# Hybrid decoder step: the value pages of the cache move from SyncE's queue to GpSimd's queue

## The chip, the cores and the metric

The kernel runs on one core of a Trainium2 chip. A core has five engines that each work through a program of their own: TensorE (PE in the profile), VectorE (DVE), ScalarE (ACT), GpSimd (POOL) and SyncE (SP). They meet only through semaphores. Any of SP, ACT and POOL can issue a DMA, and all DMAs are carried by the same 16 DMA engines of the core. The profile counts the DMAs of SP and ACT in a queue named q1 (and q10), which it calls hardware, and those of POOL in a queue named q0, which it calls software. The metric is the device time of one execution in microseconds (us); lower is better.

## What is computed

One inference step of one decoder layer, for a prompt of 256 tokens and for 8 decode requests of 4 new tokens each, with shared weights. The change concerns the attention of the decode requests to the cached past of 2048 tokens, 16 pages of 128 tokens for each request, which lie scattered in a pool of pages:

```python
def moba_sample(q, k, v, cache_k, cache_v, page_table):
    ...
        page_sums = cache_k.astype(jnp.float32).sum(axis=1)
        means = page_sums[page_table[:, :nbf * ppb]].reshape(DB, nbf, ppb, H, dh).sum(axis=2) / MOBA_BLOCK
        idx, valid = moba_select(qh, means, nbf)
        ...
        sel_k = cache_k[pages, offs, h_ix]
        sel_v = cache_v[pages, offs, h_ix]
        o = moba_attend(qh, q_pos, own_k, own_v, own_pos, sel_k, sel_v, sel_pos, valid)
```

Each head picks the three blocks of 256 past tokens whose mean key fits its query best and attends to them and to the new tokens. The kernel loads all 16 key pages and all 16 value pages of each request and masks what was not picked. Around this stand an input projection, a gated linear attention (GLA), an output projection, an expert layer that gathers rows of two large tables, and a last gated projection.

## The kernel before

The program runs through these stages, each a stretch of the span: the input projection for part of the columns (to about 220 us), the eight decode requests (about 220 to 710 us), GLA and the prompt's attention, the output projection, and from about 1040 us the expert layer, whose gathers keep the DMA engines full.

In the stage of the requests, `request(b)` on TensorE does the following in this order: a projection tile of GLA in halves (`gla_tile`, line L852), the scores of the key groups 1, 2 and 3 of the next request between those halves (`pages_scores`, L805; four pages in a group), small matmuls for the block choice, the transposition of the probabilities (`turn`), and then `values` (L868). `values` goes through the 16 value pages of the request in eight pairs. After pair 3 it does the first key group of the request after the next (`early`), then pairs 4 and 5, then the second half of the third `gla_tile`, then pairs 6 and 7, and a last small matmul (L873). In this document V0 to V7 are those pairs.

Two rings of buffers limit how far loads run ahead. Keys have room for two groups of four pages (tile `big`), values for four pairs of pages, in buffers that are left over elsewhere: V0 and V4 lie in `wring`, V1 and V5 in `states`, V2 and V6 in `big`, V3 and V7 in `big` and `subk`. So V4 can only be loaded when V0 has been used. TensorE says so by semaphores: `k_free` after each key group, `v_free` after each pair, `gproj_free` after each projection tile. The loads raise `k_in`, `v_in` and `gproj_in`, on which TensorE waits.

SyncE issues all these loads in one order that is written out by hand in `request_loads(b)`. Since it works through its program in order, a wait for one buffer also holds back what stands behind it. A page's number is read from the page table first (`value_load`; TENSOR_LOAD in the rows), then its DMA of 512 KB (128 rows of 4 KB) is issued. GpSimd has nothing to do in this stage: it sets a tile of ones at the start and then waits for `sot_mm`, at the end of the requests, to load and store the GLA states.

Of the kernel before, what the change touches and what calls it, by code (L numbers as in the profile page):

```python
# [18 lines left out]
DB, TQ = 8, 4  # L19
# [3 lines left out]
NPG = PAST // PAGE  # L23
# [17 lines left out]
NMO = 24  # L41
GT3 = (NIN - NMO) // DB
NOUT, NPQ, NPLE = 16, 8, 16
SLOTS = 4
# [8 lines left out]
NCONST = 12  # L53
# [27 lines left out]
def program(nc, A, O):  # L81
    ctx = ExitStack()
    with ctx:
        def sb(name, shape, dt=F32):
            return ctx.enter_context(nc.sbuf_tensor(name, shape, dt))

        def sem(name):
            return ctx.enter_context(nc.semaphore(name))
# [17 lines left out]
        pages = sb("pages", [1, DB * NPG], I32)  # L106
# [11 lines left out]
        vring = ([wring[:, SLOTS - 1, j * 1024:(j + 1) * 1024] for j in range(2)] + [states[:, j, :] for j in (1, 2)] +  # L118
                 [vnat[:, t, 0:1024] for t in range(3)] + [subk[:, :, :].rearrange("p h k -> p (h k)")])
# [123 lines left out]
        def sems(text):  # L243
            return [sem(n) for n in text.split()]

        subk_in = sem("subk_in")
        const_in, x_again, late_in, ple_in = sems("const_in x_again late_in ple_in")
# [4 lines left out]
        w_slots_free = sem("w_slots_free")  # L252
# [5 lines left out]
        vt_done, vt_out = sems("vt_done vt_out")  # L258
# [10 lines left out]
        v_in = [sem(f"v_in{i}") for i in range(4)]  # L269
        k_free, v_free = sems("k_free v_free")  # L270
# [20 lines left out]
        NG = NPG // 4  # L291
        W_OUT, W_PQ = NMO // SLOTS, (NMO + NOUT) // SLOTS
        n_pages = A["kT"].shape[0]
# [12 lines left out]
        def then_plain(eng):  # L306


            eng.sem_inc(waits_over, 1)

        @block.sync
        def _(sp):
# [15 lines left out]
            def k_pages(b, *groups):  # L328
                for g in groups:
                    sp.wait_ge(k_free, b * NG + g + 1)  # L330
                    for pg in range(4):
                        page = sp.value_load(pages[0:1, bass.ds(b * NPG + g * 4 + pg, 1)], min_val=0, max_val=n_pages - 1)
                        sp.dma_start(kring[:, (g % 2) * 4 + pg, :, :].rearrange("p h k -> p (h k)"),
                                     A["kT"][bass.ds(page, 1), :, :].rearrange("a p c -> p (a c)")).then_inc(k_in[g % 2], 16)

            def v_pages(b, *pairs):
                for g in pairs:
                    sp.wait_ge(v_free, b * 2 * NG + g + 1)
                    for pg in range(2):
                        page = sp.value_load(pages[0:1, bass.ds(b * NPG + g * 2 + pg, 1)], min_val=0, max_val=n_pages - 1)  # L340
                        sp.dma_start(vring[(g % 4) * 2 + pg],
                                     A["v"][bass.ds(page, 1), :, :].rearrange("a p c -> p (a c)")).then_inc(v_in[g % 4], 16)

            def gla_weights(b, j):
                sp.wait_ge(gproj_free, b * GT3 + j + 1)
                sp.dma_start(wring[:, j, 0:WT], A["w_in"][bass.ds(b * GT3 + j, 1), :, :]
                             .rearrange("a p w -> p (a w)")).then_inc(gproj_in[j], 16)
# [23 lines left out]

            def request_loads(b, following=True, second=True):

                v_pages(b, 0)
                v_pages(b, 1)
                if following:
                    k_pages(b + 1, 3)
                    gla_weights(b + 1, 0)
                v_pages(b, 2)
                v_pages(b, 3)  # L380
                if second:
                    k_pages(b + 2, 0)
                    k_pages(b + 2, 1)
                if following:
                    gla_weights(b + 1, 1)
                v_pages(b, 4)
                v_pages(b, 5)
                if second:
                    k_pages(b + 2, 2)
                v_pages(b, 6)  # L390
                v_pages(b, 7)
                if following:
                    gla_weights(b + 1, 2)

            with sp.Fori(0, DB - 2) as b:
                request_loads(b)
# [44 lines left out]
        @block.gpsimd  # L441
        def _(pool):
            pool.memset(ones[:, :], 1.0).then_inc(ones_set, 1)

            def state_load(b, par):
                pool.dma_start(gstate[par], A["s0"][bass.ds(b, 1), :, :].rearrange("a p c -> p (a c)")).then_inc(state_in[par], 16)  # L446

            def state_store(b, par):
                pool.wait_ge(state_new, b + 1)
                then_plain(pool)  # L450
                pool.dma_start(O["s_new"][bass.ds(b, 1), :, :].rearrange("a p c -> p (a c)"), gstate[par]).then_inc(state_out, 16)
                pool.wait_ge(state_out, (b + 1) * 16)
                then_plain(pool)

            pool.wait_ge(sot_mm, DB)
            state_load(0, 0)
            state_load(1, 1)
            with pool.Fori(0, DB // 2 - 1) as i:
                for par in range(2):
                    state_store(2 * i + par, par)  # L460
                    state_load(2 * i + 2 + par, par)
            for par in range(2):
                state_store(DB - 2 + par, par)
            pool.memset(small[:, 21:22], 0.0).then_inc(states_gone, 1)

            def gather_u(j):
                if j < 2 * P and j % PK == 0:
                    pool.wait_ge(top_done, tops.index(j // PK) + 1)  # L470
                if j == 2 * P:
                    pool.wait_ge(late_idx, 1)
                if j >= UR:
                    pool.wait_ge(u_read, j - UR + 1)
                then_plain(pool)
                pool.indirect_dma_start(uring[j % UR], None, A["u"],  # L476
                                        bass.IndirectOffsetOnAxis(ap=eidx[:, j:j + 1], axis=0)).then_inc(u_in[j % UR], 16)

            def gather_v(j):
                before = j - VR  # L480
                if before >= 0:
                    pool.wait_ge(pe_units, before + 1)
                then_plain(pool)
                pool.indirect_dma_start(vring2[j % VR], None, A["vt"],  # L484
                                        bass.IndirectOffsetOnAxis(ap=eidx[:, j:j + 1], axis=0)).then_inc(vt_in[j % VR], 16)

            for j in range(LAG):
                gather_u(j)
            for j in range(NU):
                if j == 1:  # L490
                    pool.wait_ge(query_mm, NPQ)
                if j == 3:
                    pool.wait_ge(cn_mm, 12)
                if j + LAG < NU:
                    gather_u(j + LAG)
                gather_v(j)
# [1214 lines left out]
```

## Time and profile before

| | |
|---|---|
| time of three runs | 2597.93, 2603.82 and 2602.25 us; median 2602.25 us |
| the profiled execution | 2601.44 us, of which the span of instructions is 2599.9 us |
| TensorE busy, share of the span | 2100.1 us, 81% |
| VectorE, ScalarE, GpSimd busy | 43%, 15%, 30% |
| mean granted TensorE clock | 0.949 of full speed |
| moved by DMA | 854.86 MB, mean 329 GB/s |

The profiled execution took 0.81 us less than the median of the three runs, and 1.5 us of its time lie outside the span. Shares of busy time are means over all stages; the stage of the requests, which the change touches, is about a fifth of the span.

### The profile page before, as it was taken

To read this page: it belongs to the slowest core of one execution; us is meant where nothing else is said; L and a number is where in the kernel's file an instruction comes from. 1 tells how busy PE (TensorE), PEld (TensorE's weight loads), DVE (VectorE), ACT (ScalarE), POOL (GpSimd) and SP (SyncE) were. 2 spreads that over 40 slices of the span, in tenths; PEclk is the share of its full clock that TensorE was granted. 3 is DMA by queue.
4 is the path that set the end of the run, shared out by engine and by line. 5 is a ranking of instruction groups with operands and counts; after the bars stand their busy time and mean duration, and the time that the engine had idled before them with its cause. 6 is when DMAs were issued, how large, how long until landed. Compare 5 with 4: busy or idle time off the path is not lost.

```text
span 2599.9 us, 27969 instructions
## 1 busy us (share of the span) xinstructions
PE 2100.1 (81%) x9886; PEld 1213.6 (47%) x9886; DVE 1124.8 (43%) x2197; ACT 378.6 (15%) x788; POOL 786.1 (30%) x598
## 2 busy tenths in 40 slices
PE   8997899998878999777777777777777777777797
PEld 5775556555567776522222222223232222223566
DVE  2000010011066315876766766766656554443412
ACT  2000010100153001211111111111111101101111
POOL 0000000000000002655555646556555444542410
PEclk9997999998866999999999999999999998998999
DMA  4447989897521334999999999999999999999971
GB/s 161 138 145 284 368 333 350 345 365 286 219 85 65 142 129 186 420 421 421 422 421 422 421 421 421 421 421 409 421 422 421 422 421 420 416 421 380 397 301 68
DMA packets 139863, 854.86 MB, mean 329 GB/s; under 512 B 16385, under 2 KB 17218, under 8 KB 54258
## 3 DMA queue, kind: packets, MB, share of 16 engines
q0 software_dynamic: 85248, 612.41, 57.0%
q1 hardware_dynamic: 53938, 238.80, 24.0%
q10 hardware_dynamic: 576, 2.36, 0.2%
q8 instruction: 57, 0.93, 0.1%
q14 instruction: 44, 0.36, 0.0%
HBM read 844.07 MB, written 9.44 MB: 328 GB/s over the span
## 4 chain that ended last, share of the span: by engine, by line
PE 39%; DMA 38%; issue 6%; DVE 6%; POOL 5%; ACT 3%; SPq 3%; POOLq 0%; DVEq 0%; ACTq 0%
DMA wring<-in_vt,big 22%; PE ps L759 11%; DMA aT<-in_vt,big 8%; PE ps L852 6%; PE ps L1144 6%; DMA big<-in_vt,big 5%; PE ps L1169 4%; POOL big L476 3%; DVE big L1512 2%; PE ps L805 2%; PE ps L868 2%; PE ps L1033 1%; DMA subk<-in_v 1%; SPq L340 1%; PE ps L1160 1%
## 5 line engine op out<-in xcount | busy, mean ns | idle before, releaser
L1512 DVE CUSTOM_DVE_ANT_0 big<-big 128x2048 f32<-128x2048 f32 x288 | 660.3, 2293 | 247.1 <-DMA big<-in_u,big 216.4
L476 POOL DMA_INDIRECT big<-in_u,big x288 | 425.9, 1479 | 396.4 <-DVE big L1494 180.0
L1144 PE MATMUL ps<-aT,wring 128*128 128x512 f32 x816 | 381.0, 611 | 141.8 <-DMA aT<-in_vt,big 141.2
L1144 PE MATMUL ps<-wring 128*128 128x512 f32 x816 | 376.4, 605 | 135.9 <-DMA wring<-in_vt,big 135.9
L1144 PEld LDWEIGHTS ps<-aT,wring 128*128 128x128 f32 x816 | 149.3, 193 | 373.5 <-issue 199.9
L1144 PEld LDWEIGHTS ps<-wring 128*128 128x128 f32 x816 | 147.8, 191 | 363.5 <-issue 188.1
L1144 PE MATMUL ps<-big,wring 128*128 128x512 f32 x416 | 194.0, 610 | 71.0 <-DMA big<-in_vt,big 71.0
L671 ACT ACTIVATE wring<-ident,big 128x128 f32<-128x128 f32 x256 | 101.9, 400 | 1008.7 <-PE ps L1144 1008.7
L446 POOL DMA_DIRECT2D big<-in_s x8 | 4.6, 571 | 730.4 <-PE ps L881 711.1
L484 POOL DMA_INDIRECT aT<-in_vt,big x114 | 147.1, 1290 | 209.0 <-PE ps L1144 172.0
L852 PE MATMUL ps<-aT,wring 128*128 128x288 f32 x768 | 204.6, 422 | 1.4 <-ACT big L545 1.4
L484 POOL DMA_INDIRECT wring<-in_vt,big x116 | 133.2, 1149 | 209.1 <-PE ps L1144 144.5
L759 PE MATMUL ps<-aT,wring 128*128 128x288 f32 x768 | 186.5, 407 | 0.0
L852 PEld LDWEIGHTS ps<-aT,wring 128*128 128x128 f32 x768 | 146.1, 195 | 54.4 <-issue 16.9
L759 PEld LDWEIGHTS ps<-aT,wring 128*128 128x128 f32 x768 | 146.1, 190 | 40.3 <-issue 0.4
L1144 PEld LDWEIGHTS ps<-big,wring 128*128 128x128 f32 x416 | 76.3, 193 | 187.6 <-issue 99.5
L1499 DVE RECIPROCAL states<-states 128x1 f32<-128x1 f32 x24 | 3.9, 163 | 223.4 <-ACT big L638 223.4
L484 POOL DMA_INDIRECT big<-in_vt,big x58 | 70.5, 1215 | 92.2 <-PE ps L1144 73.7
L1284 DVE TENSOR_TENSOR xT<-xT,ps 128x512 f32<-128x512 f32 x8 | 5.5, 688 | 206.6 <-PE ps L823 206.6
L759 PE MATMUL ps<-big,wring 128*128 128x288 f32 x384 | 93.3, 406 | 0.0
L805 PE MATMUL ps<-big,states 128*32 128x128 f32 x2048 | 69.2, 292 | 23.0 <-DMA big<-in_kT 22.1
L759 PEld LDWEIGHTS ps<-big,wring 128*128 128x128 f32 x384 | 73.1, 190 | 20.0
(305 smaller groups left out, 2039.0 us busy)
## 6 DMA issues: line engine op xcount, KB each, us to landing
big<-in_kT SPq DMA_DIRECT2D x128, 512.0 KB, 6.4
wring<-in_w_in SPq DMA_DIRECT2D x48, 1024.0 KB, 5.9
big<-in_v SPq DMA_DIRECT2D x48, 512.0 KB, 6.6
wring<-in_v SPq DMA_DIRECT2D x32, 512.0 KB, 5.4
states<-in_v SPq DMA_DIRECT2D x32, 512.0 KB, 5.8
wring<-in_w_out SPq DMA_DIRECT2D x16, 1024.0 KB, 4.8
big<-in_w_ple SPq DMA_DIRECT2D x9, 1024.0 KB, 25.5
subk<-in_v SPq DMA_DIRECT2D x16, 512.0 KB, 6.9
```

The costliest lines, as they stand in the source:

```text
L340: page = sp.value_load(pages[0:1, bass.ds(b * NPG + g * 2 + pg, 1)], min_val=0, max_val=n_pages - 1)
L476: pool.indirect_dma_start(uring[j % UR], None, A["u"], bass.IndirectOffsetOnAxis(ap=eidx[:, j:j + 1], axis=0)).then_inc(u_in[j % UR], 16)
L484: pool.indirect_dma_start(vring2[j % VR], None, A["vt"], bass.IndirectOffsetOnAxis(ap=eidx[:, j:j + 1], axis=0)).then_inc(vt_in[j % VR], 16)
L671: act.activation(diag[:, j % 4, 0:n], token[:, :], ACT.Copy, scale=coef[:, j:j + 1]).then_inc(diag_set, 1)
L759: mm = pe.matmul(ps[:, k, 0:N], wring[:, k, kt * P:(kt + 1) * P], rhs[:, kt, :], start=(kt == 0), stop=(kt == KT - 1))
L805: mm = pe.matmul(ps[j * TS:(j + 1) * TS, 0, g * PAGE:(g + 1) * PAGE], qpad[:, h * TS:(h + 1) * TS], kring[:, (g % 2) * 4 + j, h, :], start ...
L852: mm = pe.matmul(ps[:, 3, 0:N], wring[:, j, kt * P:(kt + 1) * P], aT[:, kt, :], start=(kt == 0), stop=(kt == KT - 1))
L868: mm = pe.matmul(ps[j * TS:(j + 1) * TS, 6 + c, :], sprobT[:, (g // 2) * P + j * TS:(g // 2) * P + (j + 1) * TS], vring[2 * (g % 4) + pg][ ...
L1033: mm = pe.matmul(ps[:, k, 0:N], wring[:, k, kt * P:(kt + 1) * P], proj[:, OT + kt, :], start=(kt == 8), stop=(kt == 7))
L1144: mm = pe.matmul(ps[:, 4 * t + c, :], diag[:, j % 4, :], vring2[j % VR][:, c * 512:(c + 1) * 512], start=(j % P == 0), stop=(j % P == P - ...
L1169: mm = pe.matmul(ps[:, 4 + j % 4, 0:T], wple[j][:, kt * P:(kt + 1) * P], xT[:, kt, 0:T], start=(kt == 0), stop=(kt == KT - 1))
L1512: dve.tensor_tensor_reduce(prod, uring[j % UR], cnat[:, tile_of(j), :], 1.0, 0.0, ALU.mult, ALU.add, hid[:, j:j + 1]).then_inc(u_read, 1)
```

## The change

The eight `v_pages` calls leave `request_loads` on SyncE, and GpSimd gets a loop over the eight requests that loads the pairs V0 to V7 of each in turn. Before the loop it waits for the constants (the page table), for the end of the first projection and for the new values of the requests, since the ring's buffers were used by these. Each pair still waits for `v_free`. Semaphores, buffers and bytes are the same, and key pages and weights stay on SyncE in the order that they had among themselves.

```diff
-            def v_pages(b, *pairs):
-                for g in pairs:
-                    sp.wait_ge(v_free, b * 2 * NG + g + 1)
-                    for pg in range(2):
-                        page = sp.value_load(pages[0:1, bass.ds(b * NPG + g * 2 + pg, 1)], min_val=0, max_val=n_pages - 1)
-                        sp.dma_start(vring[(g % 4) * 2 + pg],
-                                     A["v"][bass.ds(page, 1), :, :].rearrange("a p c -> p (a c)")).then_inc(v_in[g % 4], 16)
-
...
             def request_loads(b, following=True, second=True):
 
-                v_pages(b, 0)
-                v_pages(b, 1)
                 if following:
                     k_pages(b + 1, 3)
                     gla_weights(b + 1, 0)
-                v_pages(b, 2)
-                v_pages(b, 3)
                 if second:
                     k_pages(b + 2, 0)
                     k_pages(b + 2, 1)
                 if following:
                     gla_weights(b + 1, 1)
-                v_pages(b, 4)
-                v_pages(b, 5)
                 if second:
                     k_pages(b + 2, 2)
-                v_pages(b, 6)
-                v_pages(b, 7)
                 if following:
                     gla_weights(b + 1, 2)
...
+            def v_pages(b, g):
+                pool.wait_ge(v_free, b * 2 * NG + g + 1)
+                for pg in range(2):
+                    page = pool.value_load(pages[0:1, bass.ds(b * NPG + g * 2 + pg, 1)], min_val=0, max_val=n_pages - 1)
+                    then_plain(pool)
+                    pool.dma_start(vring[(g % 4) * 2 + pg],
+                                   A["v"][bass.ds(page, 1), :, :].rearrange("a p c -> p (a c)")).then_inc(v_in[g % 4], 16)
+
+            pool.wait_ge(const_in, 16 * NCONST)
+            pool.wait_ge(w_slots_free, NMO + SLOTS)
+            pool.wait_ge(vt_out, 6)
+            with pool.Fori(0, DB) as b:
+                for g in range(2 * NG):
+                    v_pages(b, g)
 
             pool.wait_ge(sot_mm, DB)
             state_load(0, 0)
```

On SyncE, before, in the body of the loop over the requests, behind the second projection tile (`wring<-in_w_in`): the second page of V4 and both pages of V5 are read from the table and issued, and then the four key pages of group 2 (`big<-in_kT`) begin with a wait for `k_free`; V6 stands behind them.

```order
L341 DMA wring<-in_v 128x1024
L338 REGISTER_ALU
L340 ISA [waits v_free]
L340 TENSOR_LOAD pages
L340 ISA x2
L341 ISA
L341 DMA states<-in_v 128x1024
...
L330 REGISTER_ALU
L332 ISA [waits k_free]
L332 TENSOR_LOAD pages
L332 ISA x2
L333 ISA
L333 DMA big<-in_kT 128x1024
```

On SyncE, now, at the same place: the key pages follow the projection tile directly. No value page is left between them.

```order
L337 REGISTER_ALU
L338 ISA [waits gproj_free]
L338 DMA wring<-in_w_in 128x2048
L330 REGISTER_ALU
L332 ISA [waits k_free]
L332 TENSOR_LOAD pages
L332 ISA x2
L333 ISA
L333 DMA big<-in_kT 128x1024
```

On GpSimd, before, the load of the states follows the tile of ones and waits for the end of the requests:

```order
L443 MEMSET ones 128x128
L446 DMA big<-in_s 128x1024 [waits sot_mm]
L446 DMA big<-in_s 128x1024
```

On GpSimd, now, the loop over the value pages stands between them; a page takes the same five kinds of rows there as on SyncE:

```order
L427 MEMSET ones 128x128
L450 UNCONDITIONAL_BRANCH [waits vt_out,w_slots_free,const_in]
L450 ISA
L442 ISA [waits v_free]
L442 TENSOR_LOAD pages
L442 ISA x2
L444 ISA
L444 DMA wring<-in_v 128x1024
...
L450 COMPARE_AND_BRANCH
L430 DMA big<-in_s 128x1024 [waits sot_mm]
```

So the value pages no longer stand in line with the key pages at issue, and the first four pairs of the first request no longer stand behind the key groups that SyncE issues first.

## Rows read from the trace of the kernel before

**Rows 1.** The timeline of TensorE in request 2: start us, us, instruction [idle before]

```profile
397.76 5.82 PE L852 MATMUL ps<-aT,wring 128*128 128x288 f32 x16
...
410.08 0.60 PE L868 MATMUL ps<-wring,xT 128*32 128x512 f32 x2
...
412.22 1.96 PE L805 MATMUL ps<-big,states 128*32 128x128 f32 x64
...
417.53 2.89 PE L868 MATMUL ps<-wring,xT 128*32 128x512 f32 x8 [3.29 <-DMA wring<-in_v]
420.31 2.60 PE L868 MATMUL ps<-states,xT 128*32 128x512 f32 x8
422.83 4.15 PE L852 MATMUL ps<-aT,wring 128*128 128x288 f32 x16
428.09 1.91 PE L868 MATMUL ps<-big,xT 128*32 128x512 f32 x8 [1.11 <-DMA big<-in_v]
430.61 0.62 PE L868 MATMUL ps<-big,xT 128*32 128x512 f32 x1 [0.60 <-DMA subk<-in_v]
```

**Rows 2.** The timeline of SyncE's queue in the same stretch

```profile
411.52 1.50 SPq L341 DMA_DIRECT2D wring<-in_v  x2
...
416.35 3.83 SPq L333 DMA_DIRECT2D big<-in_kT  x4
...
424.81 0.34 SPq L341 DMA_DIRECT2D subk<-in_v  x1
```

**Rows 3.** The chain of waits: the last page of V7, then request 6's last pairs

```profile
424.81 5.76 DMA subk<-in_v
...
655.52 1.87 PE ps L868 x16
```

**Rows 4.** Windows: us, engines busy (x), granted clock, DMA share, GB/s

```profile
414.00:417.00 3.00, 0.23 (x12) 0.14 (x3) 1.50 (x9) 0.00 (x0) 0.00 (x0) 1.00 0.88 287
423.00:426.00 3.00, 3.00 (x13) 2.37 (x14) 0.00 (x0) 0.00 (x0) 0.00 (x0) 1.00 1.02 412
```

**Rows 5.** Line L340 and tile in_v: durations in ns (min/median/max) of a page's issue

```profile
L340 SPq TENSOR_LOAD <-pages x128: 265/268/287, 262.3 to 695.1; - x128
...
L341 SPq DMA_DIRECT2D big<-in_v x48: 332/333/333, 273.3 to 694.7; - x48
...
DMA to landing us min/median/max: 3.3/6.0/10.0
```

**Rows 6.** The tile of the state loads, which GpSimd issues

```profile
L446 POOL DMA_DIRECT2D big<-in_s x8: 527/530/711, 712.3 to 811.0; - x8
...
DMA to landing us min/median/max: 3.6/3.7/8.4
```

**Rows 7.** DMA queues from 2431 to 2434 us: packets, MB, share of 16 engines

```profile
q1 hardware_dynamic: 95, 0.67, 53.1%
q0 software_dynamic: 89, 0.60, 47.4%
```

**Rows 8.** The start of the stage: timelines of ScalarE, SyncE and TensorE

```profile
221.34 2.98 ACT L519 ACTIVATE big<-ps 128x512 f32<-128x512 f32 x6 [0.75 <-PE ps L789]
...
227.17 7.98 SPq L333 DMA_DIRECT2D big<-in_kT  x8
...
263.04 1.50 SPq L341 DMA_DIRECT2D wring<-in_v  x2
...
235.92 3.64 PE L805 MATMUL ps<-big,states 128*32 128x128 f32 x64 [7.85 <-DMA big<-in_kT]
...
279.33 3.64 PE L805 MATMUL ps<-big,states 128*32 128x128 f32 x64 [4.98 <-DMA big<-in_kT]
```

**Rows 9.** GpSimd's gathers: the page's group, and one beside a VectorE instruction

```profile
L476 POOL DMA_INDIRECT big<-in_u,big x288 | 425.9, 1479 | 396.4 <-DVE big L1494 180.0
...
1020.17 2.29 DVE L1512 CUSTOM_DVE_ANT_0 big<-big 128x2048 f32<-128x2048 f32 x1 [6.98 <-ACT wring L627]
1020.41 2.87 POOL L476 DMA_INDIRECT big<-in_u,big  x1 [0.31 <-issue]
```

## The prediction

> **What bounds the kernel now.** I read the page first: the stage of the requests is the one that the change touches, and every later stage starts from its end, so what is won or lost there goes through to the end. Then I read the timeline of TensorE in one request of the middle, beside that of SyncE's queue. TensorE works without a gap through the first half of a request. It stands still only in `values`: V0 to V3 are there, but it waits 3.29 us for V4, 1.11 us for V6 and 0.60 us for V7 [rows 1]. That follows from the ring. V4 may be loaded when V0 is used. The last matmuls of V0 and V1 start at 410.08 and take 0.60 us, so I set R = 410.7 us for this moment, and count from it. SyncE issues the first page of V4 at 411.52, R + 0.8, and the last of V7 at 424.81 [rows 2]. That one lands 5.76 us later [rows 3], at 430.57, R + 19.9, and there TensorE starts on V7. Between V5 and V6 SyncE issues four key pages, at 416.35 [rows 2].
>
> The question is what makes these 19.9 us: the order in SyncE's queue, or the bytes. Twelve pages land between R and V7's end, eight of values and four of keys, 512 KB each. While the queue is full, the DMA engines are at a share of 1.02 and move 412 GB/s [rows 4], so a page takes 524,288 B / 412 GB/s = 1.27 us and twelve take 15.3 us. From the first issue to the last landing there are 430.57 - 411.52 = 19.05 us. What is left, 3.75 us, is the way of one page alone without its own 1.27 us (a page that GpSimd loads alone lands after 3.7 us [rows 6], so 2.4 us), and some 1.4 us in which the engines are not yet filled: from 414 to 417 us they moved 287 GB/s [rows 4]. SyncE issues a page every 1.17 us (two starts in 1.50 us, the last of them 0.33 us long [rows 2, 5]), faster than the engines carry them. So this burst is bound by bytes, not by the issue.
>
> **The change part by part.** *Issue on SyncE:* 128 value pages of 1.17 us leave its queue, 150 us in all. They lie beside transfers that take longer, and are worth nothing by themselves.
>
> *Issue on GpSimd:* the trace has no `value_load` on GpSimd. On SyncE a page costs 1.17 us, of which 0.33 us are the DMA, so 0.84 us for reading the page's number; the read itself (TENSOR_LOAD) is 0.27 us of it [rows 5]. A DMA of the same shape takes 0.53 us on GpSimd [rows 6]. If GpSimd reads the next number while it writes descriptors, a page costs 0.84 us; if it does one after the other, 0.84 + 0.53 = 1.37 us. I take 1.2 us. At that pace the last page of V7 goes out at R + 0.84 + 7 x 1.2 = R + 9.2 instead of R + 14.1, and SyncE, no longer busy with V4 and V5, issues the key pages at the end of the key scores before them (412.22 + 1.96 = 414.18, R + 3.5) plus 0.8, R + 4.3 instead of R + 5.7.
>
> *The six bursts that keys share (requests 0 to 5):* now two queues feed the engines at once. Where both have work, late in the trace, they got 95 and 89 packets in 3 us, 53% and 47% of the engines' time [rows 7]: each gets half. So the four key pages, there from about R + 4.3 + 2.4 = R + 6.7, take as many packets as the value pages do until they are through. That is eight pages of both, 10.2 us, to R + 16.9; the value pages that are still missing, more than one, come alone after that. V7 is the last of the same twelve pages, as before, and lands at R + 0.84 + 19.05 = R + 19.9. V5 comes later: V4 and V5 now land at about R + 6.9 and, at half the rate, R + 11.8 instead of R + 9.6 (420.31 [rows 1]). Then V5 (1.91 us, as V6), the GLA half tile (4.15 us) and V6 (1.91 us) end at R + 19.8 [rows 1]. That is just in time for V7. So the term is 0 for each request. Bounds: -3.6 us (V7 no longer waited for, see the first rival) and +1.3 us (see the third).
>
> Here the Trainium skill speaks against the change. Its page "DMA: Bandwidth & Descriptors", section "Issuing engines are not separate DMA queues", says that DMAs issued by SyncE, ScalarE and GpSimd run on the same 16 engines and that issuing from several saves only the issuing time. By that rule this term is 0 too; the equal halves above agree with it.
>
> *First landing:* the quickest value page that SyncE loads lands after 3.3 us [rows 5], the quickest state page of GpSimd after 3.6 us [rows 6]. If V4 comes 0.3 us later eight times, that is 2.4 us; V5 and V7 then still wait for bytes, so I take +0.5 us, from 0 to 2.4.
>
> *The start:* GpSimd's loop starts when the last new values are copied, at 221.34 + 2.98 = 224.3 us; before, V0 of request 0 was issued at 263.04 [rows 8]. These eight pages are 10.2 us of transfer, and they meet the eight key pages that SyncE issues from 227.17 [rows 8] and for which TensorE waits. Key group 2 (scores at 235.92) comes 4 to 5 us later, group 3 some 6 us, and what follows is put off by about 6.2 us. Later this is given back: key group 3 of request 1 stood behind V0 and V1 in SyncE's queue, and TensorE waited 4.98 us for it until 279.33 and then took 3.64 us for its scores [rows 8] instead of 1.96 [rows 1]. With the value pages long there it comes in time, which saves 4.98 + 1.68 = 6.7 us. Sum -0.5 us; bounds -6.7 (the delay is hidden) and +6.5 (nothing is given back).
>
> *The last two requests* have no key pages in their burst, and GpSimd's pace of 0.84 to 1.37 us is about the 1.27 us of a page: 0.
>
> Sum: -0.5 + 6 x 0 + 0.5 = 0. The profiled execution's 2601.44 us stay, and the median of the runs shown, 0.81 us above it, stays too: 2602 us. A measurement of this kernel can tell some 0.2%, 5.2 us, from no change.
>
> **The rivals.** *The value pages get ahead of the keys.* If the engines serve the value pages first, all eight are there at R + 0.84 + 3.75 + 8 x 1.27 = R + 14.8, before the half tile ends at 422.83 + 4.15, R + 16.3. TensorE then does V6 and V7 together in 1.87 us, as in request 6 [rows 3], instead of 3.63 + 1.91 us from the tile's end. That saves 3.7 us in six requests, 22 us: 2580 us. For it: the value pages start 3.5 us earlier than the keys, and their whole issue is over at R + 9.2. Against it: the equal halves [rows 7].
>
> *GpSimd is slow at it.* If a page takes 0.84 us and as long as a gather does on average, 1.48 us [rows 9], that is 2.3 us. V7 then lands at R + 0.84 + 7 x 2.3 + 3.65 = R + 20.6, 0.7 us later in six requests, and in the last two, where it was needed at R + 16.3, 4.3 us later: 13 us, 2615 us. It decides from 2.2 us a page in the six (15.4 us / 7) and from 1.7 us in the two. For it: a gather took 2.87 us beside a VectorE instruction of 2.29 us [rows 9]. Against it: a plain DMA took 0.53 us each time but one or two [rows 6].
>
> The Trainium skill has a rule for this: "SBUF — State Buffer", section "Who interferes with whom", says that GpSimd cannot write descriptors while VectorE runs an instruction in a mode with two ports. The gather row above goes with it. In the burst VectorE is busy for 1.50 us with nine instructions [rows 4]. If V5's descriptors waited for all of it, V5 would come 1.5 us later, which would cost up to 1.4 us in six requests: 2611 us. I count this in the same case.
>
> *V5 comes so late that TensorE's clock falls.* V4 took 2.89 us and a half tile in the same request 5.82 us, where 1.91 and 4.15 us are usual [rows 1]: TensorE ran some of it at the lower of its two levels. If the longer wait for V5 costs the half tile behind it 1.67 us, and 0.1 to 0.4 us of that are hidden, it is 1.3 us in six requests: 2610 us.
>
> **How the numbers follow.** No change 0.50 (2597 to 2607), values ahead 0.22 (2580), GpSimd slow 0.14 (2615), clock 0.14 (2610). The start alone can carry the first case over 5.2 us: 0.05 to faster, 0.04 to slower. Of the two slow cases 0.04 may be too small to see. So faster 0.27, same 0.45, slower 0.28. The range for 8 in 10 goes from 2580 to 2616 us; the first case's own is 2597 to 2607.
>
> **What would show it.** In the profile after, V7's last page lands 19 to 20.5 us after V0 and V1 are used, the key pages between R + 4 and R + 8 take longer to land than 5.8 us, and V5 is waited for longer than before. The DMAs of in_v on GpSimd start 0.84 to 1.37 us apart. At the start the scores of key group 2 begin near 240 us, but the first `values` at the same time as before. I am wrong if both queues don't share evenly over so short a burst, or if reading a page's number on GpSimd takes over a microsecond longer than on SyncE.

## The result and the profile after

The changed kernel takes 2612.86 us (median of 14 runs, 2605.01 to 2616.5) against 2601.88 us of the kernel before in the same runs (2595.69 to 2606.04): a ratio of 1.004, 95% interval 1.0031 to 1.005. It is slower by about 11 us. The profiled execution took 2610.83 us, with a span of 2609.3 us, 9.4 us more than before; TensorE's mean granted clock is 0.942 instead of 0.949. Lines behind the old `v_pages` are one lower now: L867 for L868, L851 for L852, L804 for L805, L872 for L873.

The timeline of TensorE in request 2, as in [rows 1]:

```profile
412.90 0.60 PE L867 MATMUL ps<-wring,xT 128*32 128x512 f32 x2
...
415.05 1.95 PE L804 MATMUL ps<-big,states 128*32 128x128 f32 x64
...
420.74 3.18 PE L867 MATMUL ps<-wring,xT 128*32 128x512 f32 x8 [3.69 <-DMA wring<-in_v]
427.79 3.39 PE L867 MATMUL ps<-states,xT 128*32 128x512 f32 x8 [3.87 <-DMA states<-in_v]
431.11 4.32 PE L851 MATMUL ps<-aT,wring 128*128 128x288 f32 x16
435.36 0.74 PE L867 MATMUL ps<-big,xT 128*32 128x512 f32 x3
...
437.32 1.90 PE L872 MATMUL ps<-big,xT 32*32 32x512 f32 x4
```

R, the moment when V0 and V1 are used, is 412.90 + 0.60 = 413.5 us here. A wait of 3.87 us for V5 has come up, where there was none [rows 1]. V5 itself takes 3.39 us instead of 2.60: more of it runs at the lower clock (0.68 granted on the mean from 427 to 430 us). The waits for V6 and V7 are gone: both are worked through together from 435.36.

The timelines of GpSimd and then of SyncE's queue there, which answer to [rows 2], with the last page of V7 and the first of the next request's V0:

```profile
414.84 0.53 POOL L444 DMA_DIRECT2D wring<-in_v  x1 [30.30 <-issue]
416.09 0.53 POOL L444 DMA_DIRECT2D wring<-in_v  x1 [0.72 <-issue]
417.43 0.53 POOL L444 DMA_DIRECT2D states<-in_v  x1 [0.81 <-issue]
...
423.89 0.53 POOL L444 DMA_DIRECT2D subk<-in_v  x1 [0.73 <-issue]
425.56 0.53 POOL L444 DMA_DIRECT2D wring<-in_v  x1 [1.14 <-issue]
```

```profile
417.84 4.21 SPq L333 DMA_DIRECT2D big<-in_kT  x4
```

The first page goes out at R + 1.34, and the eight pages of the burst follow one another every (423.89 - 414.84) / 7 = 1.29 us, the last at R + 10.4. The keys go out at R + 4.34, between the first and the second page of V5.

The chain of waits, and the tile subk (V7's last page) alone:

```profile
418.69 9.05 DMA states<-in_v
427.79 3.39 PE ps L867 x8
431.18 4.25 PE ps L851 x16
```

```profile
L444 POOL DMA_DIRECT2D subk<-in_v x1: 527/527/527, 423.9 to 423.9; - x1
...
DMA to landing us min/median/max: 11.5/11.5/11.5
```

The chain now goes through V5, which takes 9.05 us to land where the last page of V7 was in it before with 5.76 us [rows 3]. V5 lands at 427.74, R + 14.2. V7 lands at 423.89 + 11.5 = 435.4, R + 21.9, in the same tenth of a microsecond in which TensorE comes to V6. So both things that can bound a request have moved: against R + 9.6 and R + 19.9 [rows 1, 3], V5 lands 4.6 us later and V7 2.0 us. The requests differ. In requests 0, 1, 2 and 5 V5 lands at R + 13.6 to 14.7 and V7 at R + 21.8 to 22.5; in requests 3 and 4 they land at R + 12.6 and R + 20.5.

Windows (columns as in [rows 4]) and the DMA queues from 366 to 369 us, in request 1:

```profile
356.40:359.40 3.00, 1.99 (x72) 1.90 (x64) 0.55 (x5) 0.00 (x0) 1.36 (x3) 1.00 0.60 191
359.40:362.40 3.00, 0.00 (x0) 0.00 (x0) 1.01 (x5) 0.00 (x0) 1.05 (x2) 1.00 0.88 268
362.40:365.40 3.00, 2.87 (x8) 0.45 (x8) 0.00 (x0) 0.00 (x0) 1.20 (x3) 0.64 0.92 341
365.40:368.40 3.00, 0.12 (x2) 0.00 (x0) 0.00 (x0) 0.00 (x0) 1.11 (x3) 0.50 1.03 421
368.40:371.40 3.00, 2.91 (x8) 0.55 (x8) 0.00 (x0) 0.00 (x0) 0.33 (x1) 0.50 1.02 419
```

```profile
q1 hardware_dynamic: 173, 0.64, 52.3%
q0 software_dynamic: 171, 0.63, 51.0%
```

The burst begins slowly: 191 and 268 GB/s in its first six microseconds. TensorE stands still from 359.4 to 362.4 and waits for V4. Its granted clock falls while it works on V4 (0.64 on the mean) and is 0.50, the level of 1.2 GHz, through the wait for V5 and V5 itself. Meanwhile each queue gets half of the engines' time (173 and 171 packets), as in [rows 7].

The start, as in [rows 8]:

```profile
240.38 3.57 PE L804 MATMUL ps<-big,states 128*32 128x128 f32 x64 [12.54 <-DMA big<-in_kT]
250.41 3.64 PE L804 MATMUL ps<-big,states 128*32 128x128 f32 x64 [6.46 <-DMA big<-in_kT]
...
281.54 1.91 PE L804 MATMUL ps<-big,states 128*32 128x128 f32 x61
```

Key group 2 comes 4.5 us later than before, group 3 at 250.41, and the wait of 4.98 us at 279.33 [rows 8] is gone.

Where the time went can be added up from the first rows of two lines of TensorE in each request: the matmuls of `block_sums` (L817 before, L816 after) and the last matmuls of `values` (L873 before, L872 after). I call the stretch from the end of `values` to the next `block_sums` the first half of a request, and that from `block_sums` to the end of `values` the second. Of the difference of 9.7 us at the end of request 7, the second halves of requests 0 to 5 bring +10.2, the first halves of 1 to 5 -1.7, the start -0.5, request 6 -1.4 and request 7 +3.1. The +10.2 lie in requests 0, 1, 2 and 5 (+9.9); requests 3 and 4, where V5 and V7 came earlier, bring +0.3 together. The first halves gain because fewer of their half tiles run at the lower clock (a half tile took 5.82 us in [rows 1]). In request 7 a half tile that took 4.13 us before runs at the lower clock:

```profile
676.19 4.13 PE L852 MATMUL ps<-aT,wring 128*128 128x288 f32 x16
```

```profile
682.79 5.82 PE L851 MATMUL ps<-aT,wring 128*128 128x288 f32 x16
```

That is 1.7 of the 3.1 us there; the rest is a V4 that lands a microsecond later after R (7.5 instead of 6.5 us).

### The profile page after: what moved, and what is told of

Its sections match the earlier page's. It is cut to its first block, busy times and chain, and to the rows that moved or that the text cites. A ratio compares the mean times of both kernels' runs of the same rounds, so it can differ in the third digit from the quotient of the medians.

```text
span 2609.3 us, 28036 instructions
## 1 busy us (share of the span) xinstructions
PE 2100.8 (81%) x9886; PEld 1210.4 (46%) x9886; DVE 1124.9 (43%) x2197; ACT 378.6 (15%) x788; POOL 851.0 (33%) x727
## 4 chain that ended last, share of the span: by engine, by line
PE 41%; DMA 38%; DVE 6%; issue 6%; POOL 5%; ACT 3%; POOLq 1%; SPq 0%; DVEq 0%; ACTq 0%
DMA wring<-in_vt,big 15%; DMA aT<-in_vt,big 14%; PE ps L758 11%; PE ps L851 8%; PE ps L1143 6%; DMA big<-in_vt,big 5%; PE ps L1168 4%; POOL big L475 3%; PE ps L867 2%; DVE big L1511 2%; DMA states<-in_v 2%; PE ps L804 2%; DMA big<-in_u,big 1%; PE ps L1032 1%; PE ps L1159 1%
## 5 line engine op out<-in xcount | busy, mean ns | idle before, releaser
L851 PE MATMUL ps<-aT,wring 128*128 128x288 f32 x768 | 204.3, 421 | 1.4 <-ACT big L544 1.4
L444 POOL DMA_DIRECT2D wring<-in_v x32 | 17.1, 535 | 519.4 <-issue 519.4
L851 PEld LDWEIGHTS ps<-aT,wring 128*128 128x128 f32 x768 | 145.8, 195 | 58.2 <-issue 20.8
L804 PE MATMUL ps<-big,states 128*32 128x128 f32 x2048 | 67.1, 286 | 26.7 <-DMA big<-in_kT 25.8
L758 PEld LDWEIGHTS ps<-big,wring 128*128 128x128 f32 x384 | 73.0, 190 | 20.2
```

Source lines behind the costliest of these rows:

```text
L758: mm = pe.matmul(ps[:, k, 0:N], wring[:, k, kt * P:(kt + 1) * P], rhs[:, kt, :], start=(kt == 0), stop=(kt == KT - 1))
L804: mm = pe.matmul(ps[j * TS:(j + 1) * TS, 0, g * PAGE:(g + 1) * PAGE], qpad[:, h * TS:(h + 1) * TS], kring[:, (g % 2) * 4 + j, h, :], start ...
L851: mm = pe.matmul(ps[:, 3, 0:N], wring[:, j, kt * P:(kt + 1) * P], aT[:, kt, :], start=(kt == 0), stop=(kt == KT - 1))
```

## The experiments

All ratios are to the kernel before on the same chip, whose medians there were 2600.96 to 2602.86 us. Means of the two halves over requests 1 to 5, in us, from the profiled executions, by the two lines just named. They are of one execution each, and the medians of more:

| kernel | first half | second half | median us | ratio (95%) |
|---|---|---|---|---|
| before | 38.30 | 18.73 | 2601.88 | |
| changed | 37.96 | 20.11 | 2612.86 | 1.004 (1.0031 to 1.005) |
| e5: keys between values, one queue | 37.96 | 21.41 | 2612.11 | 1.0034 (1.002 to 1.0047) |
| e11: e5, half tile before V5 | 37.63 | 20.41 | 2605.02 | 1.0014 (1.0004 to 1.0023) |
| e9: all on GpSimd | 38.91 | 20.61 | 2616.7 | 1.006 (1.0045 to 1.0075) |
| e10: changed, half tile before V5 | 39.83 | 22.61 | 2637.01 | 1.013 (1.0113 to 1.0146) |
| e13: e10, weights as late as before | 38.64 | 19.25 | 2612.54 | 1.005 (1.0037 to 1.0062) |
| e1: changed, keys last | 43.21 | 16.43 | 2616.19 | 1.0067 (1.0049 to 1.0084) |
| e3: changed, start held | 37.63 | 20.36 | 2609.0 | 1.0023 (1.0009 to 1.0037) |
| e4: changed, next V0 to V3 held | 43.39 | 20.55 | 2647.4 | 1.0176 (1.0163 to 1.0189) |
| e6: changed, keys on GpSimd too | 40.95 | 15.64 | 2603.1 | 0.9999 (0.9986 to 1.0013) |
| e7: changed, keys after V5 | 41.03 | 16.26 | 2611.03 | 1.0033 (1.0018 to 1.0048) |
| e2: before, keys behind V7 | 39.01 | 14.65 | 2581.13 | 0.992 (0.9907 to 0.9932) |
| e8: before, keys last | 39.28 | 14.46 | 2587.23 | 0.9943 (0.9929 to 0.9957) |
| e12: e2, half tile before V4 | 37.97 | 13.85 | 2563.11 | 0.9852 (0.9837 to 0.9866) |

**First round: the order of service.** My theory after the result was that two queues share the engines without regard to what is needed first. Four kernels were to test it and to split off the start.

*e1*, the changed kernel with key group 2 behind the weights of the half tile:

```
-                if second:
-                    k_pages(b + 2, 2)
                 if following:
                     gla_weights(b + 1, 2)
+                if second:
+                    k_pages(b + 2, 2)
```

> The changed kernel, but SyncE issues key group 2 of the request after the next only behind the third projection tile, so that no key page is under way while V4 to V7 load. Theory A (the key pages on the other queue take half of the engines from V5, TensorE then waits for V5 and runs V5 and the half tile at the lower clock level): V5 lands about 10 us after V0 and V1 are used instead of 13.6, V6 and V7 are there when the half tile ends, values takes about 20 us from there instead of 25.6 to 26.9, so some 6 us less in each of six requests: 2612.9 - 35 = about 2578 us, between 2570 and 2590, faster than the kernel before as well. Theory B (GpSimd's issue itself, its later first page and its pace, is what costs): V5 still comes late, time stays at 2608 to 2614 us. Theory C (the start or the clock of other stages): within 3 us of the changed kernel.

It was 0.67% slower than before: a miss for the theory's number. The second half did get short (16.43 us), but the first grew to 43.21. The timeline of TensorE in the first half of request 3, and GpSimd's and SyncE's queues ahead of it:

```profile
450.18 1.95 PE L804 MATMUL ps<-big,states 128*32 128x128 f32 x64 [1.37 <-DMA big<-in_kT]
```

```profile
437.71 0.53 POOL L444 DMA_DIRECT2D big<-in_v  x1 [4.33 <-issue]
...
441.66 0.53 POOL L444 DMA_DIRECT2D subk<-in_v  x1 [0.73 <-issue]
```

```profile
435.95 12.98 SPq L333 DMA_DIRECT2D big<-in_kT  x8
```

GpSimd loads V2 and V3 of the next request as soon as their buffers are free, at 437.71 to 441.66, long before they are used. They take their half of the engines from eight key pages which TensorE then waits for (18.4 us in seven waits for keys from 300 to 650 us, where before there was none). The collision has moved to the next first half.

*e2*, the kernel before with the keys behind V7, all on SyncE:

```
-                if second:
-                    k_pages(b + 2, 2)
                 v_pages(b, 6)
                 v_pages(b, 7)
+                if second:
+                    k_pages(b + 2, 2)
```

> The kernel before, all loads on SyncE, but key group 2 is issued behind V7 instead of between V5 and V6. If the twelve pages of a burst bind it by bytes (theory A), V7 lands about 15 us after V0 and V1 are used instead of 19.9, TensorE does V6 and V7 together when the half tile ends, and 3.7 to 4.2 us go in each of six requests: 2601.9 - 24 = about 2578 us, between 2572 and 2588. If the wait for V4 to V7 is set by the way of a page and not by bytes, nothing moves: 2598 to 2604 us.

A hit: 2581.13 us, faster than both kernels. TensorE in request 2:

```profile
408.47 1.91 PE L868 MATMUL ps<-wring,xT 128*32 128x512 f32 x8 [2.92 <-DMA wring<-in_v]
411.80 1.91 PE L868 MATMUL ps<-states,xT 128*32 128x512 f32 x8 [1.42 <-DMA states<-in_v]
413.64 4.15 PE L852 MATMUL ps<-aT,wring 128*128 128x288 f32 x16
...
419.58 1.90 PE L873 MATMUL ps<-big,xT 32*32 32x512 f32 x4
```

No wait for V6 or V7 is left, and the half tile runs at the full clock. In the first half nothing was lost to speak of (39.01 against 38.30 us): in one queue the keys stand ahead of the next request's value pages.

*e3*, the changed kernel with `pool.wait_ge(qk_done, 1)` ahead of GpSimd's loop, so that the first value pages don't meet the first keys:

> The changed kernel, but GpSimd's first value pages wait until the key groups of request 0 are used (about 247 us), instead of going beside them from 226 us. If the late keys at the start cost what they seem to (scores of group 2 at 240.4 instead of 235.9, of group 3 at 250.4 instead of 241.8, of the next group at 261.4 instead of 253.3) and it is not given back, 6 to 8 us less than the changed kernel: 2605 to 2607. If it is given back, as the values of request 0 begin at 293.5 against 294.1 before, the pages now only meet the next key groups: within 3 us of 2612.9.

2609.0 us, ratio 1.0023 (1.0009 to 1.0037): some 4 us of the 11 come back. The changed kernel loses nothing at its start in the ledger above (-0.5), so these 4 us are not a loss that the start causes. The two profiled executions (2607.72 and 2610.83 us) are equal up to the end of request 6 (663.87 and 663.91). In request 7 e3 gains 2.1 us, and 1.7 of them are the half tile of 5.82 us above, which takes 4.13 us here. Whether the medians differ by this alone is not shown.

*e4*, the changed kernel with the next request's V0 to V3 held until V7 is used:

```
-                pool.wait_ge(v_free, b * 2 * NG + g + 1)
+                pool.wait_ge(v_free, b * 2 * NG + max(g + 1, 4))
```

> The changed kernel, but V0 of the next request waits until V7 is used, so that it does not land beside V6 and V7 as it does in the trace after. If V5 and its clock are what binds (theory A): within 3 us of 2612.9, since V6 and V7 are there in time anyway. If the next request's pages take the time from V6 and V7 (theory D): V7 lands 1.3 to 2.5 us sooner and six requests give 6 to 10 us, 2603 to 2607 us.

2647.4 us, ratio 1.0176 (1.0163 to 1.0189). The eight pages then go out from 448.95 to 457.90 us and meet the key groups of the first half, which wait behind them. Holding value pages back makes the collision worse, not better: the first halves grow to 43.39 us. In the second halves, where no page of the next request is under way any more, V7 lands at R + 21.3 to 22.2 all the same. So the next request's pages are not what makes V7 late.

**Second round: is it the sharing, or GpSimd?** e1 left open whether a good order in two queues can be had, and whether GpSimd itself costs.

*e5* shares without GpSimd. The kernel before, with pages of keys between V5's pages by hand (`k_page`, `v_page` load one page):

```
                 v_pages(b, 4)
-                v_pages(b, 5)
-                k_pages(b + 2, 2)
+                k_page(b + 2, 2, 0)
+                v_page(b, 5, 0)
+                k_page(b + 2, 2, 1)
+                k_page(b + 2, 2, 2)
+                v_page(b, 5, 1)
+                k_page(b + 2, 2, 3)
                 v_pages(b, 6)
```

> The kernel before, all on SyncE, with key group 2's four pages put between the value pages by hand in the order in which they landed in the changed kernel (V4a V4b V5a K V5b... here V4a V4b K V5a K K V5b K V6 V7). Theory A (the loss is the order of service: V5's second page lands behind key pages that nobody needs yet): V5b lands some 2.5 to 4 us later after R than the 9.6 of before, TensorE waits for V5 and drops its clock as in the changed kernel, about 2608 us (2604 to 2614). Rival B (GpSimd's slow issue and the second queue in themselves cost): no GpSimd in it, so within 0.2% of before, 2598 to 2605.

A hit: 2612.11 us. TensorE in request 2, where R is 413.7, and V7's last page:

```profile
420.25 1.91 PE L885 MATMUL ps<-wring,xT 128*32 128x512 f32 x8 [2.99 <-DMA wring<-in_v]
428.28 3.63 PE L885 MATMUL ps<-states,xT 128*32 128x512 f32 x8 [6.13 <-DMA states<-in_v]
431.84 4.61 PE L869 MATMUL ps<-aT,wring 128*128 128x288 f32 x16
...
438.25 1.90 PE L890 MATMUL ps<-big,xT 32*32 32x512 f32 x4
```

```profile
428.90 0.34 SPq L341 DMA_DIRECT2D subk<-in_v  x1
```

V5 comes late, is waited for, and runs at the lower clock with part of the half tile behind it, as in the changed kernel, with no second queue in it. But the edit does more than that. The first key page waits for its buffer until R + 4.3 and holds V5 back behind it, so V5 lands at R + 14.5 to 15.1, on the mean 1.3 us later than in the changed kernel. V7's last page goes out at R + 15.2 instead of R + 14.1 and lands 5.7 us later, at R + 20.9, a microsecond later than before. So e5 shows that a late V5 costs time without GpSimd; how much of the changed kernel's loss that is, it does not tell to the microsecond.

*e6* and *e7* try to repair the two queues. In e6 GpSimd issues key group 2 of each request as well, behind V7 and ahead of the next V0 (`k_pages(b + 2, 2)` in its loop). In e7 SyncE waits before that group until V5 is used (`sp.wait_ge(v_free, b * 2 * NG + 10)`).

> The changed kernel with key group 2 of every request issued by GpSimd behind V7 and ahead of the next request's V0, so that one queue orders all of these pages again and SyncE's queue holds only key groups 0, 1, 3 and weights. Theory A (order): V5b lands about R+11.1 and V7b about R+16 as where the keys stood last, the key pages land before the next request's first value pages and so before they are needed, no collision in the next first half: 2582 to 2592. Rival B (GpSimd's issue and pace cost): no better than 2605.

> The changed kernel with SyncE holding key group 2 until TensorE has used V5, by a wait; two queues as before. Theory A: V5b and V7b land as early as in the kernel with the keys behind the half tile's weights (R+11.1, R+16.1), the keys are issued some R+15 and land by about R+22, early enough for the next first half: 2580 to 2592. Rival B: 2605 or more, since GpSimd still issues the pages.

Both miss: 2603.1 and 2611.03 us. Their second halves are short (15.64 and 16.26 us), but the first halves are 41 us long. (The profiled execution of e6 took 2613.14 us, 10 us over its median.) In e6, TensorE waits 2.27 us in the first half of request 3; the value pages of that request are issued by GpSimd from 428.83 to 437.90 us, ahead of the key pages on SyncE:

```profile
451.31 1.96 PE L820 MATMUL ps<-big,states 128*32 128x128 f32 x64 [2.27 <-DMA big<-in_kT]
```

```profile
439.02 3.82 SPq L334 DMA_DIRECT2D big<-in_kT  x4
```

*e8* has the order of e1 in the one queue of the kernel before:

> The kernel before with the order that was slow with two queues (key group 2 behind the half tile's weights), all on SyncE. Theory A (two queues share engines without regard to need): in one queue the keys stand ahead of the next request's value pages and are served first, so no collision: 2578 to 2590. Rival C (keys issued that late come late in any queue): 2610 or more, as with two queues.

A hit: 2587.23 us, 29 us less than the same order in two queues. In both pairs with the same order (before and changed, e8 and e1) SyncE's one queue wins. The second queue is GpSimd's in both, so these pairs don't part the sharing from GpSimd's issue; no run shares between SyncE and ScalarE.

**Third round: GpSimd alone, and which wait bounds.** *e9* moves everything that `request_loads` issues, and the key pages and tile weights ahead of it, to GpSimd, in the order of before:

```
-                    sp.wait_ge(v_free, b * 2 * NG + g + 1)
+                    pool.wait_ge(v_free, b * 2 * NG + g + 1)
...
-            with sp.Fori(0, DB - 2) as b:
+            with pool.Fori(0, DB - 2) as b:
                 request_loads(b)
```

> All key pages, value pages and half tile weights of the eight requests issued by GpSimd, in the order of the kernel before: one queue again, but GpSimd's. Theory A (the loss is that two queues share the engines without regard to need): V5b lands within 1 us of before and nothing pairs up; only GpSimd's later first issue (0.5 us a request) and its pace (1.26 us a page against 1.17) are left, 2602 to 2609. Rival B (GpSimd's queue in itself is what costs): 2610 or more.

2616.7 us: rival B's number, and my theory's range missed. One queue in the right order is no faster than two when that queue is GpSimd's. GpSimd's timeline in request 2, and the chain there:

```profile
413.57 0.53 POOL L414 DMA_DIRECT2D wring<-in_v  x1 [2.97 <-issue]
...
427.82 0.53 POOL L414 DMA_DIRECT2D subk<-in_v  x1 [0.74 <-issue]
```

```profile
427.82 5.38 DMA subk<-in_v
```

Twelve pages go out in 427.82 - 413.57 = 14.25 us, where SyncE took 424.81 - 411.52 = 13.29 us [rows 2], and the first one is 0.5 us later after R. So V7 lands at 433.2, R + 21.0, a microsecond later than before; V5 lands at R + 10.6, also a microsecond later, and is not what the chain runs through: it runs through V7 again. In the ledger that is +5.0 us in five of the six second halves. Request 4 alone brings +5.6, with a wait of 3.49 us for V6 at the lower clock. There GpSimd stood idle for 2.87 us before V6's first page, where it was 0.82 us in request 2:

```profile
542.57 0.53 POOL L414 DMA_DIRECT2D big<-in_v  x1 [2.87 <-PE ps L873]
```

V6's buffer had been free since V2 was used, 10 us before, so it was not that wait; what held it I did not find out. The first halves bring another +3.0 and request 7 +2.7.

*e10*: TensorE's half tile moved ahead of V5 in the changed kernel, to fill the wait. *e11*: the same in e5.

```
-                    if g == NG + 2:
+                    if g == NG + 1:
                         gla_tile(b, 2, 1)
```

> The changed kernel with TensorE's half tile moved ahead of V5, so that 4.15 us of work stands in V5's wait. Theory A1 (V5's late arrival and the clock that falls in its wait are what costs): a request gets some 1.5 to 2.5 us shorter, 2598 to 2604. Rival A2 (V7, which itself lands 2 us later than before, bounds the request all the same): V7b still lands about 20.5 us after the scores begin and the request ends 1.9 us behind it, 2609 to 2614.

> The kernel with the keys put between the value pages by hand in SyncE's queue, with TensorE's half tile moved ahead of V5. There V7b lands 19.4 to 20.6 us after the scores begin and the request ends 2.5 to 4.3 behind it, so V5's lateness is what bounds it. Theory A1: the end comes to V7b + 1.9, about 1.5 us less in each of six requests, 2600 to 2605. Rival: the half tile ahead of V5 gives nothing, 2610 to 2614.

e11 is a hit: 2605.02 us, 7 of e5's 9 us back. So V5's wait and what it does to the clock are most of what e5 paid for. V7 bounds the request now: it lands at R + 21.2 in request 2, and the six second halves are still 10.0 us longer than before (16.3 in e5). e10 was told by neither theory: 2637.01 us. SyncE's queue and then V7's page in request 2:

```profile
437.99 0.33 SPq L338 DMA_DIRECT2D wring<-in_w_in  x1
```

```profile
445.39 1.06 PE L867 MATMUL ps<-big,xT 128*32 128x512 f32 x1 [2.97 <-DMA subk<-in_v]
```

The half tile's end frees its weight buffer. SyncE issues the next megabyte into it at once, while V7's page, issued at 433.17, is still on its way, and V7 lands at 445.35, 12.2 us after its issue. It is the same fault once more: work that is not needed yet takes its half. *e13* therefore gives the buffer free only with V6's first matmul:

```
-                if second:
+                if second and j < 2:
                     mm.then_inc(gproj_free, 1)
...
+                            if g == NG + 2 and c == 0 and pg == 0:
+                                mm.then_inc(gproj_free, 1)
```

> The changed kernel with the half tile ahead of V5, as in the run that was 24 us slower, but the tile's weight buffer is given free only with V6's first matmul, so that SyncE issues the next weights no earlier than in the changed kernel. If they were what delayed V7 there, V7b lands again about 18.9 to 20.9 us after the scores begin. Theory A1 (V5's wait and the falling clock alone bound the changed kernel): six requests get 1.5 to 2.5 us shorter each, 2598 to 2604. Theory A2 (V7 lands late as well, and each of the two is enough): the request still ends 1.9 us behind V7b, within 4 us of the changed kernel, 2607 to 2615.

2612.54 us, no different from the changed kernel: theory A2. TensorE in request 2:

```profile
420.23 4.15 PE L851 MATMUL ps<-aT,wring 128*128 128x288 f32 x16
424.31 1.91 PE L867 MATMUL ps<-states,xT 128*32 128x512 f32 x8
428.91 1.91 PE L867 MATMUL ps<-big,xT 128*32 128x512 f32 x8 [2.69 <-DMA big<-in_v]
```

V5 is not waited for any more, and V6 is instead. The profiled execution of e13 is the fastest of its six, 9 us under their median, so its halves in the table flatter it: in it V7 lands at R + 20.2 to 21.5 and the second halves are shorter than the changed kernel's. That a late V7 keeps the request as long in the other five is what the median suggests, not what a trace shows.

*e12* puts together what worked: e2, and the half tile ahead of V4 (`if g == NG:`).

> The kernel before with key group 2 behind V7 (all on SyncE) and TensorE's half tile moved ahead of V4, into the wait for V4. In the run with the keys last, V4b lands 5 us after the scores begin, V7b 13.3 and the request ends at 16.1 to 16.7, bounded by TensorE's work behind V4. Theory: the end comes to V7b + 1.9 = 15.2, about 1.2 us less in six requests, 2571 to 2577. Rival (other waits take its place, the weights of the tile or the next first half): 2579 to 2584.

2563.11 us, 39 us (1.5%) less than before and better than expected. The second halves of requests 0 to 5 are 5.9 us shorter than in e2, about as forecast; the first halves (5.2 us) and request 7 (5.7 us) came on top. In request 2:

```profile
402.06 4.15 PE L852 MATMUL ps<-aT,wring 128*128 128x288 f32 x16
406.31 1.91 PE L868 MATMUL ps<-wring,xT 128*32 128x512 f32 x8
408.86 1.91 PE L868 MATMUL ps<-states,xT 128*32 128x512 f32 x8 [0.64 <-DMA states<-in_v]
411.36 1.91 PE L868 MATMUL ps<-big,xT 128*32 128x512 f32 x8 [0.59 <-DMA big<-in_v]
```

The wait for V4 is filled with the half tile, the clock stays up, and the pages come just ahead of their use.

## Why the prediction was wrong

I forecast no change, 2602 us; it is 2612.86, slower. The likeliest case failed, and the third rival (V5 so late that the clock falls, 2610 us, chance 0.14) was nearest, in number and in mechanism. Its price was put in the wrong place: V5 took 3.39 us in request 2 and the half tile behind it only 4.32, where the rival had the half tile at the lower clock.

- **What bounds the kernel now** was right as far as it went: the burst from R to V7. What I missed in it is that the order in SyncE's queue is worth more than the bytes. Twelve pages land by R + 19.9, but TensorE needs only eight of them then. e2 shows that the other four can go last, for 21 us.
- **GpSimd's issue.** I took 1.2 us a page, from bounds of 0.84 and 1.37; it is 1.29, of which 0.53 is the DMA and 0.72 to 0.81 the rest, so one comes after the other. With V7's last page out at R + 10.4 in every request, the rival of a GpSimd that is slow at it, or waits for VectorE, falls. The pace costs the changed kernel nothing that a trace shows, since that page then takes 10 to 12 us to land in requests 0 to 5. What I missed is the start: the first page goes out at R + 1.34, not R + 0.84. V4's second page landed 0.4 us later in request 2 (R + 7.2, not R + 6.8); I had a term of 0.5 us for a later landing, but put it down to the way of the page. Where GpSimd issues all twelve pages (e9), start and pace together make V7 a microsecond later.
- **Equal halves** held (173 and 171 packets), and so did the keys' issue at R + 4.3. With them falls the rival in which the values get ahead.
- **V5 at R + 11.8, "just in time for V7", is the step that failed.** It landed at R + 14.2 in request 2, and at R + 12.6 to 14.7 in the six. I had the engines full from about R + 6.7 on; they moved only 191, 268 and 341 GB/s in the first nine microseconds from the scores on in request 1. And no slack was left in the sum: V5, the half tile and V6 ended at R + 19.8 for a V7 at R + 19.9, so every microsecond that V5 came later was lost, and the lower clock added to it (V5 3.39 us instead of the 1.91 that I counted). e5, with V5 at R + 14.5 to 15.1, was 9 us slower than before without GpSimd, and e11 got 7 of them back by filling the wait.
- **V7 "lands at R + 19.9, as before"** failed too: R + 21.9 in request 2. Of this 0.5 us is the later first page. In requests 3 and 4, where the engines moved 395 and 365 GB/s from R + 6 to R + 9, it landed at R + 20.5, half a microsecond later than the R + 20.0 of before on the mean; in the others they moved 285 to 345 GB/s there, and V7 landed 1.3 to 2.0 us later. So slow filling goes with a late V7, but it is worth only part of this. The next request's pages are not the rest (e4), nor is the pace of issue (V7's last page was out 3.7 us sooner than before). With V5's wait covered the median stayed where it was (e13).
- **The start, -0.5,** was right to the tenth, and partly by luck: key group 2 came at 240.38 (forecast near 240), but group 3 8.6 us later than before and not some 6, and `block_sums` of request 0 at 264.54 instead of 256.67, 7.9 us later and not 6.2. 8.4 us were given back and not 6.7, so the two errors cancel.
- **The last two requests, 0,** were -1.4 and +3.1 us, the latter from a half tile at the lower clock and a later V4.

The cause is thus shown in one part and open in another. A request ends with the later of two things, so their costs do not add up. V5 is late because key pages that nobody needs yet take half of the engines: without them in the burst V5 lands at R + 10.2 to 11.2, with GpSimd issuing all the same (e1, e6, e7), and a late V5 costs time without GpSimd too (e5, e11). V7 is late as well, by 0.3 to 2.5 us from request to request, of which only the half microsecond of the first page is explained. Why the burst fills faster in some requests than in others, and what held GpSimd in e9, stays open.

The Trainium skill's rule ("DMA: Bandwidth & Descriptors", section "Issuing engines are not separate DMA queues"), that issuing from several engines saves only issuing time, would have made this change worth nothing. The equal halves agree with it as to the engines. But e1 and e8, which load the same bytes in the same hand-written order from two queues and from one, are 29 us apart. In e1 value pages that are not needed yet land beside the keys that TensorE waits for, so a second queue also changes in which order the pages come. Part of the 29 us can be GpSimd's issue, which cost 14 us in e9.

## What to carry to other kernels

Before loads are spread over two queues, ask what the one queue's order was worth: here two queues with work shared the engines half and half (173 and 171 packets), and a load that may run ahead in one takes its half from what is needed next in the other. Where a burst is bound by bytes, look first for loads in it that are needed later and put them behind it, and fill the wait for the first page with work whose operands are already there (both together 1.5% here). A sum that ends "just in time" has no margin, and its range has to lean to the late side. A trace of one execution tells less than it seems where executions differ by as much as the effect (e13: 9 us).

## What was not expected of the hardware

- One queue issued by GpSimd (e9, 2616.7 us) was slower by about 14 us than the same order issued by SyncE, though in the burst GpSimd issued a page every 1.30 us, against 1.21 us of SyncE, and the engines need 1.27 us for one (at 412 GB/s [rows 4]).
- Two of the kernels in which GpSimd and SyncE both load spread widely from run to run: 2593.68 to 2613.14 us over 12 runs of e6 and 2600.27 to 2622.16 over 12 of e7, against 2578.99 to 2583.34 over 5 of e2. It is not shown that the second queue does this: the changed kernel's 14 runs spread by 11.5 us, those of the kernel before by 10.4.
